# An encoder layer on eight cores: norm factor applied behind the projections of the prefix, the sample's FFN joined with block 1, and the bf16 copy of the FFN weights written DRAM to DRAM

### What is the reference?

```python
sh1, sc1, ga1, sh2, sc2, ga2 = ada_modulation(c, w_ada, b_ada, x.dtype)
h = rmsnorm(x, g_norm1) * (1 + sc1) + sh1
z = h @ w_in
...
h_m, attn, state = mixers(mq, mk, mv, log_i, log_f, aq, ak, av, sinks)
h_m = rmsnorm(h_m, g_mlstm_out) * jax.nn.sigmoid(mo)
mix = jnp.concatenate([h_m, attn], axis=-1) @ w_out
x = x + ga1 * mix
h2 = rmsnorm(x, g_norm2) * (1 + sc2) + sh2
u = jnp.square(jax.nn.relu(h2 @ w_up))
x = x + ga2 * (u @ w_down)
```

### What does the change do?

Prefix: the tile goes raw through ScalarE with the channel scale alone, the projections run on it, and the token's norm factor, now one number for each row of the output, is multiplied in where PSUM is evicted (keys, gates) or into the factor that values already had. The sum of squares goes through four matmuls with one output column in place of one with 512. What the shift adds to the projections is made once by `bias` (16 matmuls of a broadcast shift, in a high and a low bf16 part) for keys, gates, values and the attention keys and values of the last block; the share in values is added once to the final state. The order of the first `w_ada` slabs is changed to 2, 3, 0, 1, with `w_k` between, and they use three buffers.

FFN: there are 9 tiles in place of the sample's and 8. Tile 0 is block 1 with the sample (160 columns) in steps 3 to 5, tile 1 has blocks 2 to 4 (384 columns) in steps 6 to 9, the others are as before. Steps 4 and 5 now follow the later steps' program and not the early one.

Scratch: `keep_slab` casts a slab from the float32 input straight to the DRAM scratch in one transfer, beginning in the prefix; all FFN tiles, the first too, read the scratch.

```diff
-        wa = [fs[0], fs[1], h2T[0], h2T[1]]
+        wa = [fs[0], fs[1], h2T[0]]
...
+        LE = 3
+        early = lambda k: 1 <= k <= LE
+        parts1 = lambda i_: i_ >= LE + 3
+        parts2 = lambda k: k >= LE
+        mix_of = lambda k: mixE if k <= LE else mixT
         sq2_of = lambda k: sqE if early(k + 1) else sqf[:, :]
-        if NPT >= 8:
-            MODS = {1: [4], 2: [5], 3: [6], 4: [7], 5: [8], 6: [9, 10], 7: [11]}
-        else:
-            MODS = {0: [4, 5, 6, 7], NPT - 1: [8, 9, 10, 11]}
+        MODS = {2: [4], 3: [5], 4: [6], 5: [7], 6: [8, 9], 7: [10, 11]}
+        MO = [2, 3, 0, 1, 4, 5, 6, 7, 8, 9, 10, 11]
+        PO = {j: p for p, j in enumerate(MO)}
...
+        NF = NMT + 1
+        FL = [("up", s) for s in range(32)] + [("dn", s) for s in range(32)]
...
+        def cols_of(f):
+            return TA if f == 0 else 384 if f == 1 else 512
...
+        def u_of(f):
+            return uA if f == 0 else uT[:, :, 0:cols_of(f)]
+
+        slot_a = [uT[:, 10:18, :], uT[:, 18:26, :], fs[0][:, :, :], fs[1][:, :, :], h2T[1][:, :, :]]
+
+        def slab_of(f, i):
+            return slot_a[i % 5] if f == 0 else fs[i % 2][:, :, :]
+
+        def ld_of(f, i):
+            if f == 0:
+                return ("ld_sl%d" % (i % 5), 16 * (i // 5 + 1))
+            return ("ld_fs%d" % (i % 2), 16 * (8 * (f - 1) + i // 2 + 1))
+
+        def used(f, i):
+            return ("p_up", 32 * f + 4 * (i + 1)) if i < 8 else ("p_dn", 8 * f + i - 7)
...
+            if 3 <= k <= 5:
+                f, n = 0, max(0, x - 8) if k == 3 else 8 + 56 * (16 * (k - 4) + x) // 32
+            else:
+                f, q = divmod(k - 2, 4)
+                if k < 6 or f >= NF:
+                    return 0, []
+                n = 64 * (16 * q + x) // 64
+            a = pos.get(f, 0)
+            pos[f] = max(a, n)
+            return f, FL[a:n]
...
-                e.matmul(ring(("n1p", t), "a_rsp", 2 * t + 1), lhsT=ones_f[:, :], rhs=rsp[t % 2], start=True, stop=True).then_inc(S("p_np"), 1)
+                pb = ring(("n1p", t), "a_rsp", 2 * t + 1)
+                for b in range(4):
+                    i = e.matmul(pb[:, b:b + 1], lhsT=rsp[t % 2][:, b * 128:(b + 1) * 128], rhs=ones_f[:, 0:1], start=True, stop=True)
+                i.then_inc(S("p_np"), 1)
+
+            def bias(key, n, w, ncols):
+                pb = ring((key,), "d_bias", n + 2)
+                for part in range(2):
+                    for kc in range(KC):
+                        i = e.matmul(pb[:, 0:ncols], lhsT=shb[:, part, kc:kc + 1].to_broadcast([128, 128]), rhs=w(kc), start=(part == 0 and kc == 0), stop=(part == 1 and kc == KC - 1))
+                i.then_inc(S("p_bias"), 1)
...
+                            if f == 0:
+                                e.wait_ge(S("d_h2s"), 1)
...
+                            m = e.matmul(pb[:, 0:N], lhsT=slab_of(f, i)[:, kc, (s % 4) * 128:(s % 4 + 1) * 128], rhs=h2_of(f)[:, kc, :], start=(kc == 0), stop=(kc == KC - 1))
...
+            mod(2)
+            n1p(0)
+            mod(3)
+            for b in range(4):
+                pkv(0, b, C_K, "pk", "d_kp4", "p_kp4")
             mod(0)
-            n1p(0)
             mod(1)
-            n1p(1)
-            mod(2)
-            mod(3)
-
-            for t in range(NPT):
-                if t == 0:
-                    e.wait_ge(S("d_wg"), 1)
-                if t + 1 < NPT and t >= 3:
-                    n1p(t + 1)
+            e.wait_ge(S("d_bias"), 2)
+            bias("bk", 1, lambda kc: win[:, kc, C_K:C_K + 512], 512)
+            e.wait_ge(S("d_wg"), 1)
+            bias("bz", 2, lambda kc: wg[:, kc, :], 8)
+            pz(0)
+            pgates_a(0)
+            for b in range(4):
+                pkv(0, b, C_V, "pv4", "d_vp", "p_vp")
+                if b == 0:
+                    pgates_b(0)
+                if b == 1:
+                    pgates_c(0)
...
                 pz(t)
-                if t > 0:
-                    pstate(t - 1)
+                n1p(t)
+                pstate(t - 1)
...
-                act(rsp[t % 2], bank(place[("n1p", t)]), AF.Ln, "a_rsp", scale=1.0 / D, bias=EPS)
+                if t >= 2:
+                    e.wait_ge(S("d_vp"), 4 * t - 4)
+                act(rst[t % 2][:, :], bank(place[("n1p", t)])[:, 0:4], AF.Ln, "a_rsp", scale=1.0 / D, bias=EPS)
                 e.wait_ge(S("a_rsp"), 2 * t + 1)
-                act(rsp[t % 2], rsp[t % 2], AF.Exp, "a_rsp", scale=-0.5)
-
-            def pre_pass(t, c0, c1):
+                act(rst[t % 2][:, :], rst[t % 2][:, :], AF.Exp, "a_rsp", scale=-0.5)
+
+            def pre_x(t, c0, c1):
...
+                    i = act(hTp[t % 2][:, c, :], xr[t % 2][:, c, :], AF.Identity, scale=gam[:, 0, 0, c:c + 1])
...
-            def pre_h(t, b):
+            def pre_k(t, b):
+                e.wait_ge(S("p_kp4"), 4 * t + b + 1)
                 if b == 0:
                     e.wait_ge(S("a_rsp"), 2 * t + 2)
-                    if t >= 2:
-                        e.wait_ge(S("p_vp"), 4 * t - 4)
-                tt(hTp[t % 2][:, :, b * 128:(b + 1) * 128], px(t, b), rsp[t % 2][:, b * 128:(b + 1) * 128].unsqueeze(1).to_broadcast([128, KC, 128]), ALU.mult, "d_hp")
+                    if t == 0:
+                        e.wait_ge(S("d_bias"), 3)
+                stt(Kp4[b], bank(place[("pk", t, b)]), rst[t % 2][:, b:b + 1], bkr, ALU.mult, ALU.add, "d_kp4")
...
+                e.wait_ge(S("a_rsp"), 2 * t + 2)
+                tt(gz[:, :, :], bank(place[("z", t)])[:, 0:32].rearrange("p (b g) -> p b g", g=8), rst[t % 2][:, :].unsqueeze(2).to_broadcast([128, 4, 8]), ALU.mult, "d_gz")
+                e.wait_ge(S("d_gz"), 2 * t + 1)
+                tt(gz[:, :, :], gz[:, :, :], bz[:, :].unsqueeze(1).to_broadcast([128, 4, 8]), ALU.add, "d_gtp")
...
+                    tt(er[:, :].rearrange("p (b h) -> p b h", h=4), E[t % 2][:, 0:16].rearrange("p (b h) -> p b h", h=4), rst[t % 2][:, :].unsqueeze(2).to_broadcast([128, 4, 4]), ALU.mult, "d_gz")
...
+                tt(vx4[b][:, :, 0:128], bank(place[("pv4", t, b)]).rearrange("p (h v) -> p h v", v=128), er[:, 4 * b:4 * b + 4].unsqueeze(2).to_broadcast([128, 4, 128]), ALU.mult, "d_vp")
...
+                    tt(h2A[:, :, 128:TA], x2v(0), rs2[:, 0:T].unsqueeze(1).to_broadcast([128, KC, T]), ALU.mult, "d_h2")
...
+                    tt(h2A[:, :, 0:128], x2v(1), rs2[:, :].unsqueeze(1).to_broadcast([128, KC, 128]), ALU.mult, "d_h2")
...
+            stt(akx, bank(place[("pkv", 0)])[:, 0:256], rst[(NPT - 1) % 2][:, 3:4], bar, ALU.mult, ALU.add, "d_ak")
+            e.wait_ge(S("d_chp"), 2 * NPT + 1)
+            for h in range(4):
+                stt(Chat[:, h, 0:128], bvr[:, h * 128:(h + 1) * 128], Chat[:, h, 128:129], Chat[:, h, 0:128], ALU.mult, ALU.add, "d_ak" if h == 3 else None)
...
+            def keep_slab(i):
+                src = wup_d[i] if i < 8 else wdn_d[i - 8].rearrange("p j n -> p (j n)").rearrange("p (a b) -> p a b", b=512)
+                dst = wup_s[i] if i < 8 else wdn_s[i - 8].rearrange("p j n -> p (j n)").rearrange("p (a b) -> p a b", b=512)
+                e.dma_start(out=dst, in_=src).then_inc(S("st_w%d" % (i // 2)), 16)
+
+            load_wa(2)
+            load_wa(3)
             e.dma_start(out=win[:, :, C_K:C_K + 512], in_=wk_d).then_inc(S("ld_wk"), 16)
+            load_wa(0)
+            load_wa(1)
             e.dma_start(out=win[:, :, C_V:C_V + 512], in_=wv_d).then_inc(S("ld_wv"), 16)
-            e.wait_ge(S("ld_xr1"), 16 * (min(4, NPT) // 2))
-            for j in range(4, 8):
-                load_wa(j)
+            e.wait_ge(S("ld_xr0"), 32)
             e.dma_start(out=win[:, :, C_AK:NA], in_=wr_d).then_inc(S("ld_wr"), 16)
+            load_wa(4)
+            load_wa(5)
             e.dma_start(out=win[:, :, NA:NIN], in_=winb_d).then_inc(S("ld_winb"), 16)
+            load_wa(6)
             e.dma_start(out=tblA[:], in_=tblA_d).then_inc(S("ld_tbl"), 16)
             e.dma_start(out=tblB[:], in_=tblB_d).then_inc(S("ld_tbl"), 16)
-            for j in range(8, 12):
-                load_wa(j)
-            e.wait_ge(S("d_rp"), 4 * NPT)
+            load_wa(7)
             e.dma_start(out=wout[:], in_=wout_d).then_inc(S("ld_wout"), 16)
-
-            def load_sl(q):
-                src = wup_d[q] if q < 8 else wdn_d[q - 8].rearrange("p j n -> p (j n)").rearrange("p (a b) -> p a b", b=512)
-                e.dma_start(out=slab_s(q), in_=src).then_inc(S("ld_sl%d" % (q % 6)), 16)
-
-            def store_sl(q):
-                dst = wup_s[q] if q < 8 else wdn_s[q - 8].rearrange("p j n -> p (j n)").rearrange("p (a b) -> p a b", b=512)
-                e.wait_ge(S("ld_sl%d" % (q % 6)), 16 * (q // 6 + 1))
-                e.dma_start(out=dst, in_=slab_s(q)).then_inc(S("st_sl%d" % (q % 6)), 16)
-
-            e.wait_ge(S("p_mod"), 12)
-            for q in range(3):
-                load_sl(q)
-            e.wait_ge(S("p_pkv"), 1)
-            e.wait_ge(S("p_stp"), NPT)
-            for q in range(3, 6):
```

(218 more changed lines are left out.)

315 lines of the change are left out of this document (110 added, 205 removed).

### Where does the old version spend its time?

How to read it: one execution, slowest core, us unless ns; L and a number is a source line. 1 busy time by engine, 2 the same in 40 slices (tenths; PEclk the granted TensorE clock), 3 DMA queues, 4 the chain that set the end, 5 groups by cost and what they waited for, 6 DMA issues and landing times.

```text
span 1789.6 us, 38538 instructions; the slowest of 8 cores (1779.2 to 1789.6 us)
## 1 busy us (share of the span) xinstructions
PE 1652.3 (92%) x13468; PEld 976.2 (55%) x13670; DVE 1003.3 (56%) x2755; ACT 812.5 (45%) x1532; POOL 91.9 (5%) x172
## 2 busy tenths in 40 slices
PE   1689977886999999999999999999999999999999
PEld 0345545674555555555555555555555555555444
DVE  4267656775655565556555655566556556654321
ACT  4577534663543454335434553455345533542120
POOL 2120011100000000000000000000000000000100
PEclk9999987998999999999999999999999999999999
DMA  9899868897234533452245224532452235224644
GB/s 194 182 201 220 188 102 226 155 209 229 107 113 131 174 107 106 130 179 105 91 131 184 97 103 130 177 107 107 130 177 107 107 130 166 95 95 122 193 149 159
DMA packets 50202, 260.10 MB, mean 145 GB/s; under 512 B 5728, under 2 KB 9984, under 8 KB 26336
## 3 DMA queue, kind: packets, MB, share of 16 engines
q1 hardware_dynamic: 26448, 173.71, 29.5%
q0 software_dynamic: 22848, 82.74, 20.8%
q10 hardware_dynamic: 720, 1.18, 0.2%
HBM read 260.99 MB, written 34.48 MB: 165 GB/s over the span
## 4 chain that ended last, share of the span: by engine, by line
PE 76%; DMA 10%; ACT 6%; issue 4%; DVE 3%; POOL 0%; DVEq 0%; ACTq 0%; POOLq 0%; SPq 0%
PE psp L512 24%; PE psp L490 20%; PE psp L249 13%; PE psp L341 6%; PE psp L474 6%; ACT sb_uT L679 3%; DMA sb_h2T<-w_ada 2%; DMA wdn_s<-sb_uT 2%; ACT sb_PmA L679 2%; DMA sb_uT<-w_down 1%; DMA wup_s<-sb_fs 1%; PE psp L454 1%; PE psp L442 1%; DMA sb_fs<-wup_s 1%; DMA sb_xr<-xp 1%
## 5 line engine op out<-in xcount | busy, mean ns | idle before, releaser
L490 PE MATMUL psp<-sb_h2T,sb_fs 128*128 128x512 bf16 x1973 | 459.3, 379 | 6.0 <-issue 2.1
L512 PE MATMUL psp<-sb_uT,sb_fs 128*128 128x512 bf16 x1975 | 459.0, 379 | 5.9 <-issue 2.2
L512 PEld LDWEIGHTS psp<-sb_uT,sb_fs 128*128 128x128 bf16 x2048 | 192.6, 98 | 206.4 <-issue 5.0
L490 PEld LDWEIGHTS psp<-sb_h2T,sb_fs 128*128 128x128 bf16 x2048 | 192.3, 98 | 205.4 <-issue 5.5
L679 ACT ACTIVATE sb_uT<-psp 128x512 bf16<-128x512 f32 (+1 forms) x294 | 177.1, 602 | 237.2 <-PE psp L490 217.2
L1069 DVE SCALAR_TENSOR_TENSOR sb_xr<-psp,sb_modT,sb_xr 128x128 f32<-128x128 f32 (+1 forms) x321 | 120.1, 424 | 271.3 <-PE psp L474 130.6
L249 PE MATMUL psp<-sb_win,sb_hT 128*128 128x512 bf16 (+3 forms) x1018 | 227.9, 363 | 9.0 <-ACT sb_PmA L679 5.3
L1059 DVE TENSOR_TENSOR sb_uT<-sb_uT 128x512 bf16<-128x512 bf16 x256 | 108.2, 423 | 180.2 <-ACT sb_uT L679 178.1
L249 PEld LDWEIGHTS psp<-sb_win,sb_hT 128*128 128x128 bf16 (+1 forms) x1056 | 104.0, 100 | 114.4 <-issue 24.1
L679 ACT ACTIVATE sb_sq<-sb_xr 128x1024 f32<-128x1024 f32 x44 | 90.9, 2066 | 109.1 <-DVE sb_rs L1079 82.7
L341 PE MATMUL psp<-sb_hT,sb_win 128*128 128x128 bf16 (+1 forms) x2112 | 125.8, 218 | 3.4 <-DVE sb_GA L1059 3.4
(11 more groups left out here) (231 smaller groups left out, 1826.0 us busy)
## 6 DMA issues: line engine op xcount, KB each, us to landing
sb_fs<-wup_s SPq DMA_DIRECT2D x64, 1024.0 KB, 5.8
sb_fs<-wdn_s SPq DMA_DIRECT2D x64, 1024.0 KB, 6.6
sb_xr<-xp SPq DMA_DIRECT2D x8, 2048.0 KB, 14.1
sb_xb<-xmb SPq DMA_DIRECT2D x32, 512.0 KB, 9.1
ym<-sb_xr POOLq DMA_DIRECT2D x56, 256.0 KB, 5.8
sb_xr<-xm POOLq DMA_DIRECT2D x12, 1024.0 KB, 8.2
sb_fs<-w_ada POOLq DMA_DIRECT2D x24, 256.0 KB, 21.0
sb_h2T<-w_ada POOLq DMA_DIRECT2D x24, 256.0 KB, 27.9
```

The costliest lines, as they stand in the source:

```text
L490: i = e.matmul(pb, lhsT=fs[q % 2][:, kc, (s % 4) * 128:(s % 4 + 1) * 128], rhs=h2T[u % 2][:, kc, :], start=(kc == 0), stop=(kc == KC - 1))
L512: i = e.matmul(pb, lhsT=w[:, j, :], rhs=uT[:, j, :], start=(j == 0), stop=(j == 31))
```

### How long did it take before?

| | us |
|---|---|
| time, median of 3 runs (lowest to highest) | 1791.57 (1789.93 to 1793.94) |
| time of the profiled execution | 1791.25 |
| its span (core 0, the slowest) | 1789.6 |
| TensorE busy | 1652.3 (92%) |
| VectorE, ScalarE, GpSimd busy | 1003.3, 812.5, 91.9 |
| DMA queue q1 (plain), q0 (issued by GpSimd), share of the 16 engines' span | 29.5%, 20.8% |

### What happened to the run time?

Slower: a run takes 4.1% more time than it did.

The changed kernel takes 1866.4 us against 1791.4 us: ratio 1.0413, 95% interval 1.0396 to 1.0430, so 75 us slower. Times here are medians of all executions of a kernel, while ratios and intervals leave out those in which half of the chip ran slower at a lower granted clock (for the changed kernel one, of 2097.6 us). The profiled execution spans 1864.3 us on core 6, the slowest.

The account below looks back on a forecast made before the run. TensorE was taken to bound the kernel behind about 450 us, losing some 115 us before. Gains of 9 + 5 + 8 + 15 + 5 = 42 us, less 9 of new waits, gave 33 us: 1759 us, range 1736 to 1790.

Parts of the forecast that it names:

- the bytes stay alike and the casts fit just ahead of the end of the joined tile: DMA: cast transfer plus plain read replace cast load plus store; cast queue busy 372 us, fitting before the joined tile ends.
- 9 us of new waits: Waits for slabs: some new ones expected, 9 us taken off the 42 us of gains.
- filling the DMA engines' hole at 225 to 250 us is a gain: Prefix and 225 to 250 us: weights begin to move without an on-chip buffer, filling the hole at DMA share 0.38.
- The way named in which it could be slower: Half-speed DRAM to DRAM casts hold up modulation slabs, then tile 0: 80 us more, near 1830; chance of slower 0.11.
- earlier slabs mean an earlier main stage: Prefix: first keys need two modulation slabs, not four, and one tile, counted as 5 us less idle time.
- TensorE's work, forecast 9 us less: Whole kernel: sample matmuls (16 us), 384 columns (30) and wide norm matmuls (10) saved; joined tile adds 37, bias 10.
- 13 us from the prefix: Prefix: first keys needing fewer slabs, 5 us; one VectorE pass less per tile and next tile sooner, 8 us.
- 15 us of waiting at 400 to 425 us go: 400 to 425 us, TensorE busy 9.95 of 25 us with DMA engines full: 15 us of waiting should go.
- 384 columns in place of 512 save time behind it: Behind 425 us, where all counts: narrower matmuls save 512 x 0.058 = 30 us.
- the granted clock rises in the early steps: 400 to 425 us: with fuller work TensorE's granted clock, 0.66 there, rises, worth 5 us.

### Why was the prediction wrong?

The main cause of the 75 us is the form of the casts that fill the scratch. From DRAM to DRAM over contiguous rows they run as packets of 32 KB that hold a DMA engine for 4.6 us each, and the engines take the two queues in turn, one record of each, so that all block and slab loads wait behind such packets. ScalarE waited 58.3 us for two blocks' inputs, once 50.5 us, and TensorE behind it. With the same bytes cast in rows of 2 KB the kernel took 1801.3 us in place of 1866.4; with four transfers a slab whose packets stayed at 16 KB, 1857.1. The order of the loads shares in it: with the casts as they are and five slab loads put behind two block loads, 1821.6.

Point by point:

- *That the bytes stay alike and the casts fit just ahead of the end of the joined tile (tile 0, block 1 with the sample), with 9 us of new waits.* This is the step that failed. The bytes and the engines' time did stay: queue q0 was busy 362 us after and 372 before. But a sum of bytes says when the last one lands, not who waits meanwhile. The new waits were 24 us for `w_ada` and 58 us for blocks, 82 in place of 9; with the casts replaced by plain stores of as many bytes the kernel took 1778.3 us, 88 less. The early steps need 0.5 MB of block input each, and that was in the queue beside the casts.
- *That filling the DMA engines' hole at 225 to 250 us is a gain.* The hole was filled, share 0.38 to 1.07, and TensorE's busy time there fell from 20.2 to 10.9 us. Filling it is not what cost: with plain stores the share was 1.03 there too, and TensorE was busy for 19.2 us. What counts is how soon the last modulation slabs and the blocks' inputs get through what fills it.
- *The way named in which it could be slower: casts at half speed, modulation slabs held up in the same queue, then the joined tile, 80 us more.* The casts did cost 88 us, but that way named a time near 1830 (its own sum, 1759 and 80, gives 1839), and the time was 1866. A part was right: TensorE waited 24 us for two modulation slabs. The speed was not half: 32 KB in 4.6 us are 7.1 GB/s an engine, 2 KB of a `w_ada` cast in 0.215 us are 9.5. And TensorE's waits for slabs from the scratch come to 0.6 us in all of the changed kernel. The loss went by the blocks' inputs, which the forecast did not follow: it looked at the queue with the casts and not at the other. A chance of 0.11 for slower was too small for a change that put 16 MB of new transfers beside the loads of a running stage.
- *That earlier slabs mean an earlier main stage.* With all `w_ada` slabs ahead of the casts the prefix ended 24 us earlier, and the kernel was 10 us slower, 1876.6: the blocks' loads waited 95 us. An earlier start was worth nothing here, since the stage's loads were held back until the casts ended.
- *TensorE's work, forecast 9 us less.* It became 11 us more in all, 1663.1 against 1652.3. By columns (0.231 us for 512) the joined tile's matmuls had been put at 37 us and the saving of the tile of 384 at 30. Four of the changed kernel's groups by form, whole span:

```profile
L526 PE MATMUL psp<-sb_h2T,sb_fs 128*128 128x384 bf16 x256 | 46.0, 326 | 0.0
...
L526 PE MATMUL psp<-sb_h2A,sb_uT 128*128 128x160 bf16 x128 | 11.1, 232 | 3.9 <-ACT sb_uT L707 3.6
L305 PE MATMUL psp<-sb_ones_f,sb_PmA 128*128 128x1 f32 x64 | 9.3, 267 | 2.7 <-DVE sb_PmA L1093 2.7
L312 PE MATMUL psp<-sb_win,sb_shb 128*128 128x512 bf16 x30 | 9.1, 465 | 1.5 <-DVE sb_shb L1073 1.5
```

  All six groups of 160 columns sum to 42.1 us for 512 matmuls, where 37 was forecast; the tile of 384 columns takes 0.180 us a matmul and saves 26 us, not 30; with 16 us for the sample's old matmuls the FFN changes by nothing. The norm's matmuls with one column cost 9.3 us against 12.5: matmuls of one column, 0.145 us each, had been taken as nearly free. The bias matmuls cost 11.5 us, near the forecast 10. So 8 us more from these where 9 less was said, a miss of 17. With plain stores TensorE was busy for 1659.3 us, 7 more than before; the changed kernel's further 4 go with its lower granted clock in steps 1 to 5, 0.83 in place of 0.95.
- *13 us from the prefix, by earlier first keys and a lighter VectorE.* Nothing came. In the kernel with plain stores, which waits for no cast, the first query projection of step 1 starts at 282.2 us, before at 282.3. In the changed kernel the first keys do start earlier, 35.8 against 61.0 us, but then TensorE waits for slabs 0 and 1 of `w_ada` until 58.7 us and runs the bias matmuls, and the second tile begins at 85.6 against 79.4 us.
- *That 15 us of waiting at 400 to 425 us go, and that 384 columns in place of 512 save time behind it.* Right, or near it, and seen once the casts are out of the way. Before, TensorE waited in the early steps for weights of the sample's FFN:

```profile
PE psp L523 <- DMA sb_uT<-w_down: 8.6, 1, 8.6
...
PE psp L523 <- DMA sb_h2T<-w_down: 4.8, 1, 4.8
```

  With plain stores neither is there. Steps 1 to 5 take 152 us against 141, for 26 us more of FFN matmuls, and TensorE is idle in them for 19 us against 30; steps 6 to 9 take 159 against 183.
- *That the granted clock rises in the early steps.* It did where no cast was in the way: with plain stores 0.95 over steps 1 to 5, against 0.88 before. In the changed kernel it fell with the new idle time to 0.83: 0.50, its lower level of 1.2 GHz, from 350 to 375 us, where TensorE did nothing, and 0.86 in the stretch from 400 us after it resumed.

What stays open: how much of the 23 us between casts in rows of 2 KB (1801.3) and plain stores (1778.3) is the wait for `w_ada` alone. Most of it points there: 21 us lie ahead of step 1 (303.1 against 282.2 us), where those waits sum to 24. But with rows of 2 KB and all of `w_ada` ahead of the casts, the issue of block 4's load moved too (from 287 to 312 us), and the kernel took 1810.8 us, so that no run shows it alone.

### What carries over to other kernels?

Before a large transfer is moved into a time in which the DMA engines seem to have room, list what small loads run there, on which queue and behind what, and give the large one short rows: in this kernel packets of 2 KB in place of 32 KB were worth 65 us with no byte saved. The casts into the chip had packets of at most one partition's row (16 KB for `w_out`); the contiguous casts from DRAM to DRAM went beyond it, 32 KB where a partition's row was 8, so the bound had to be set by hand. And in a queue or an issuing program that works in order, put the load with the nearest deadline first: moving five slab loads behind two block loads alone was worth 45 us.

### What did the runs show of the hardware?

- Contiguous DRAM to DRAM casts of 1 MB of bf16 became 32 packets of 32 KB; in four parts of 256 KB each, packets of 16 KB; over rows of 2 KB, packets of 2 KB. They took about 4.6, 2.2 and 0.285 us each while the engines were full: 7.1, 7.4 and 7.2 GB/s an engine. Size changed the length of a turn, not the rate.
- With work on both queues the DMA engines took one record of each in turn, whatever their sizes: 123 beside 120, 108 beside 110 and 115 beside 117 with packets of 32 KB, 255 beside 255 with 16 KB, 649 beside 645 with 2 KB, in stretches of 25 us and with the 4-byte record of each engine behind each transfer counted.
- Beside these the load of a block of 0.5 MB took 66.7 us in the median between 270 and 400 us with 32 KB, 45.2 with 16 KB, 13.6 with 2 KB, and 5.1 in the kernel with plain stores, which had ended by 300 us; before it was 12.7 beside packets of 8 KB.
